# Loading the experts' output weights one expert per chunk or two experts per chunk

**Profile.** One profiled execution on the slowest core, in us unless ns is written; L12 is line 12 of the kernel. 1 busy time (PEld: TensorE's weight loads), 2 busy tenths in 40 slices (PEclk: granted clock), 3 DMA queues, 4 the chain that ended last, 5 costly groups with the idle time before them and its releaser, 6 DMA issues.

```text
span 1090.7 us, 12733 instructions
## 1 busy us (share of the span) xinstructions
PE 975.8 (89%) x4850; PEld 419.7 (38%) x4851; DVE 259.8 (24%) x507; ACT 143.2 (13%) x246; POOL 32.2 (3%) x36
## 2 busy tenths in 40 slices
PE   7898989999998999889987999699978998799967
PEld 5777554333333333233422333233323342233322
DVE  4666261112111212020201220121101220122011
ACT  5466140000000000010101010100001010101000
POOL 2710000000000000000000000000000000000000
PEclk9899989999999999999999999999998999999999
DMA  8656969899999999999999999999999999999995
GB/s 265 192 193 246 397 250 419 332 422 421 421 420 422 421 423 422 422 421 422 421 422 422 422 421 422 423 423 421 422 422 423 421 422 422 423 420 423 422 422 215
DMA packets 68197, 424.87 MB, mean 390 GB/s; under 512 B 8810, under 2 KB 10892, under 8 KB 18924
## 3 DMA queue, kind: packets, MB, share of 16 engines
q1 hardware_dynamic: 68156, 424.54, 95.0%
q10 hardware_dynamic: 16, 0.00, 0.0%
HBM read 423.47 MB, written 1.05 MB: 389 GB/s over the span
## 4 chain that ended last, share of the span: by engine, by line
PE 42%; SPq 24%; DMA 21%; DVE 7%; issue 3%; ACT 3%; DVEq 0%; ACTq 0%
SPq L292 22%; DMA ring<-in_moe_w_in_dram 20%; PE bank L1266 18%; PE bank L1310 12%; PE bank L1151 3%; PE bank L1016 2%; PE bank L1325 2%; PE bank L1216 2%; DVE area L948 2%; DMA ring<-in_w_in_dram 2%; DVE area L946 1%; DVE split_parts L663 1%; PE bank L1283 1%; PE bank L1299 1%; DVE area L942 1%
## 5 line engine op out<-in xcount | busy, mean ns | idle before, releaser
L1266 PE MATMUL bank<-ring,area 128*64 128x512 f32 x2016 | 444.5, 594 | 45.6 <-DMA ring<-in_moe_w_in_dram 44.0
L1266 PEld LDWEIGHTS bank<-ring,area 128*64 128x64 f32 x2016 | 147.3, 137 | 334.5 <-issue 332.6
L1310 PE MATMUL bank<-ring,area 128*64 128x512 f32 x1024 | 233.4, 613 | 1.1 <-DMA ring<-in_moe_w_out_dram 1.1
L1310 PEld LDWEIGHTS bank<-ring,area 128*64 128x64 f32 x1024 | 74.3, 142 | 156.1 <-issue 156.1
L940 DVE TENSOR_SCALAR area<-bank 128x512 f32<-128x512 f32 x32 | 22.1, 692 | 443.2 <-PE bank L1266 443.2
L957 DVE TENSOR_TENSOR acc<-bank,acc 128x512 f32<-128x512 f32 x64 | 39.7, 682 | 293.7 <-PE bank L1325 293.7
L627 ACT ACTIVATE area<-area 128x512 f32<-128x512 f32 x32 | 20.2, 630 | 578.9 <-DVE area L940 578.9
L1016 PE MATMUL bank<-split_parts 128*128 128x512 f32 x288 | 72.3, 412 | 7.5 <-DVE split_parts L663 7.2
L1016 PEld LDWEIGHTS bank<-split_parts 128*128 128x128 f32 x288 | 57.0, 200 | 20.6 <-DVE split_parts L663 4.9
L1325 PE MATMUL bank<-area 128*128 128x512 f32 x128 | 59.2, 605 | 0.0
L1216 PE MATMUL bank<-area 128*128 128x128 bf16 x768 | 46.5, 221 | 12.5 <-DVE area L924 12.5
(11 more groups left out here) (185 smaller groups left out, 371.6 us busy)
## 6 DMA issues: line engine op xcount, KB each, us to landing
ring<-in_moe_w_in_dram SPq DMA_DIRECT2D x252, 1024.0 KB, 26.2
ring<-in_moe_w_out_dram SPq DMA_DIRECT2D x128, 1024.0 KB, 26.2
ring<-in_w_in_dram SPq DMA_DIRECT2D x5, 2048.0 KB, 13.3
ring<-in_w_out_dram SPq DMA_DIRECT2D x2, 2048.0 KB, 8.2
area<-in_moe_w_in_dram SPq DMA_DIRECT2D x4, 1024.0 KB, 10.2
ring<-in_w_in_dram SPq DMA_DIRECT2D x4, 512.0 KB, 7.8
acc<-in_x_dram SPq DMA_DIRECT2D x2, 512.0 KB, 3.8
ring<-in_rel_bias_dram SPq DMA_DIRECT2D x1, 1024.0 KB, 10.7
```

The lines of the kernel that those rows point to most:

```text
L1266: ins = pe.matmul(bank[n][64 * e:64 * e + 64, :], xeT[a][:, k, 64 * e:64 * e + 64], chunk(c + e, first)[:, n * GROUP:(n + 1) * GROUP], sta ...
L1310: ins = pe.matmul(bank[6 + dh][64 * e:64 * e + 64, :], actT[:, k, 64 * e:64 * e + 64], ring[:, (c + e) % RING, f:f + GROUP], start=False, ...
```

**Starting point.**

| what | before |
| --- | --- |
| time, median of 3 runs | 1093.07 us (1092.8 to 1097.66) |
| profiled execution | 1092.8 us, span 1090.7 us |
| TensorE (PE) busy | 975.8 us, 89% of the span |
| VectorE, ScalarE busy | 259.8 us, 143.2 us |
| bytes moved | 424.87 MB, mean 390 GB/s |
| DMA packets | 68197, of them under 8 KB: 18924 |

**Computes.**

```python
x = x + jnp.concatenate([o_gla, o_att], axis=-1) @ w_out
h2 = rms_norm(x, norm2_g).reshape(B * S, D)
...
def expert_block(args):                  # in moe_ffn; e is the block's expert
    xblk, e = args
    hc = xblk @ w_in[e] + b_in[e]        # w_in[e]: 1024 x 2048
    glu, lin = hc[:, :D_FF], hc[:, D_FF:]
    glu = jnp.minimum(glu, SWIGLU_LIMIT)
    lin = jnp.clip(lin, -SWIGLU_LIMIT, SWIGLU_LIMIT)
    act = glu * jax.nn.sigmoid(SWIGLU_ALPHA * glu) * (lin + 1.0)
    return act @ w_out[e] + b_out[e]     # w_out[e]: 1024 x 1024
```

**Modification.** A down-projection chunk now holds the same 128 rows of both experts of the job, row k * 128 + p in partition p, one row of 4 KB from each expert behind the other, in place of two adjacent rows of one expert. The slot's size and the number of chunks stay. `turn` reads contiguous columns. `down` waits for one chunk ahead of each k and counts one chunk as used after each k, where it waited for two and counted two at every second k.

```diff
@@ fill (SyncE) @@
                 else:
-                    rows, e = divmod(r - 2 * KD, 2)
-                    src = moe_w_out[0, bass.ds(quad * EPI + 2 * job + e, 1), 2 * P * rows:2 * P * (rows + 1), :]
-                    src = src.rearrange("a (p b) d -> p a (b d)", b=2)
-                    dst = buf.rearrange("p (a f) -> p a f", a=1)
+                    k = r - 2 * KD
+                    src = moe_w_out[0, bass.ds(quad * EPI + 2 * job, 2), k * P:(k + 1) * P, :]
+                    src = src.rearrange("a p d -> p a d")
+                    dst = buf.rearrange("p (a d) -> p a d", a=2)
                 sp.dma_start(dst, src).then_inc(full, 16)
@@ turn (TensorE) @@
                     for i in range(4):
-                        pair, b = divmod(i, 2)
-                        ins = pe.transpose(bank[4 + hf][:, i * P:(i + 1) * P],
-                                           act_t[:, hf, 2 * P * pair + b:2 * P * (pair + 1):2], ident[:, :])
+                        ins = pe.transpose(bank[4 + hf][:, i * P:(i + 1) * P], act_t[:, hf, i * P:(i + 1) * P], ident[:, :])
@@ down (TensorE) @@
                 for k in range(KD):
-                    rows, b = divmod(k, 2)
-                    c = a * JOB_CHUNKS + 2 * KD + 2 * rows
-                    if b == 0:
-                        arrived(it, c, False)
-                        arrived(it, c + 1, False)
+                    c = a * JOB_CHUNKS + 2 * KD + k
+                    arrived(it, c, False)
                     for dh in range(2):
                         for e in range(2):
-                            f = b * D + dh * GROUP
+                            f = e * D + dh * GROUP
                             ins = pe.matmul(bank[6 + dh][64 * e:64 * e + 64, :], actT[:, k, 64 * e:64 * e + 64],
-                                            ring[:, (c + e) % RING, f:f + GROUP], start=False, stop=(k == KD - 1),
+                                            ring[:, c % RING, f:f + GROUP], start=False, stop=(k == KD - 1),
                                             skip_group_check=True)
-                            if b == 1 and dh == 1 and (e == 0 or k < KD - 1):
-                                ins.then_inc(chunks_used, 1)
                         if k == KD - 1:
 
                             ins.then_inc(y_psum, 1)
+                        elif dh == 1:
+                            ins.then_inc(chunks_used, 1)
```

**Predicted.** The prediction took the DMA engines to bound the expert stream from about 118 us on; 4 KB pieces add 0 to 11 us, 7 us likeliest, with little given back, giving 1100 us, range 1092 to 1112.

**After the run.** The kernel now needs 0.62% more time.

| | before | after |
| --- | --- | --- |
| time, median of 9 runs | 1094.82 us | 1101.9 us |
| ratio after to before | | 1.0062 (95% interval 1.0046 to 1.0079) |
| profiled execution's span | 1090.7 us | 1099.1 us |
| DMA packets, of them under 8 KB | 68197, 18924 | 84581, 51692 |

What follows compares the result with a forecast made beforehand.

Steps and rivals of the forecast that it cites:

- The step on the end of the kernel: Last job: the end is the landing of the last up-projection chunk (1056.63 us before) plus a fixed tail.
- The step on what is given back: TensorE's side: single-chunk waits give little, as the down projection had no wait; contiguous transpose reads save at most tenths of a microsecond.
- The size of the cost per piece: Output weights' loads in 4 KB pieces: 0 to 11 us reach the end, 7 us likeliest, from attention output projection rates.
- that the DMA engines bound everything from about 118 us on: Expert stream, about 118 us to the end: DMA engines bound it, share 1.01 at 422 GB/s over 900 to 1000 us.
- that TensorE waits for the stream in each up projection: Up projections: TensorE catches up with the weight stream in each one and waits; busy 86.67 us of 100.

**Why the prediction was right.**

It said 1100 us, 6.9 us over the kernel before (1093.07 us, median of 3 runs); measured were 1101.9 us against 1094.82 us (medians of 9 runs), +7.1 us (interval of the ratio 1.0046 to 1.0079).

**The cause: the expert stream is bound by its DMA engines, and the change cuts the output weights' transfers from 8 KB into 4 KB pieces, which move at 410 GB/s in place of 422.** Both rates stand side by side in the trace after the change: 410 GB/s in a window with output weights alone, 421 in one with `w_in` alone, both with the engines full. With only the 4 KB pieces taken over (one expert per chunk, waits and counts in pairs as before) the kernel took 1102.33 us, 1.0075 times the kernel before. With 8 KB runs in HBM written to two places of 4 KB in SBUF it took 1102.24 us. So neither the second expert, nor scattered reads, nor the finer waits make the loss. Cutting the `w_in` chunks instead, twice as many, cost 17.3 us; pieces of 2 KB for the output weights ran at 387 GB/s and cost 25.6 us.

**The step on the end of the kernel held.** The prediction took the landing of the last up-projection chunk plus a fixed tail as the end. That chunk's matmuls began 8.63 us later (1056.63 to 1065.26 us), and what follows took 33.84 us against 34.07 us.

**The step on what is given back held.** It counted nothing for waiting on single chunks and next to nothing for contiguous transposes. With 4 KB pieces awaited in pairs TensorE waits 6.3 us in the down projection, with single waits 0.0 us, and the times are 1102.33 and 1101.9 us: no gain that can be measured. The transposes fell from 24.2 us (first line, before) to 22.6 us of busy time over 16 jobs, 0.1 us a job.

```profile
L1283 PE MATMUL bank<-ident,area 128*128 128x128 f32 x128 | 24.2, 314 | 22.6 <-DVE area L948 21.8
```

**The size of the cost per piece was rough.** The prediction read it from windows of 1 us in two short loads of the attention's output projection, which gave 377 to 422 GB/s, mean 407, and a cost of 0 to 11.7 us, and called 7 us likeliest. The low values were not the rate of 4 KB pieces: a long stretch shows 410. By that rate the loss is 134.2 MB / 410 GB/s - 134.2 MB / 422 GB/s = 327.3 - 318.0 = 9.3 us, 15/16 of which is 8.7 us (the output weights of the last of the 16 jobs come behind the last up-projection chunk).

**One step was wrong: that the DMA engines bound everything from about 118 us on.** The trace before, 160 to 200 us, where the first output weights are loaded, and the stretch behind it (last columns: DMA share and GB/s):

```profile
160.00:200.00 40.00, 38.51 (x236) 15.85 (x234) 10.50 (x30) 2.73 (x5) 0.00 (x0) 1.00 0.78 323
...
200.00:300.00 100.00, 95.48 (x474) 35.38 (x471) 18.63 (x42) 6.38 (x11) 0.00 (x0) 0.97 1.01 422
```

And after:

```profile
160.00:200.00 40.00, 38.20 (x235) 15.68 (x234) 11.75 (x35) 2.73 (x5) 0.00 (x0) 1.00 0.82 328
...
200.00:300.00 100.00, 94.90 (x452) 34.41 (x452) 17.31 (x40) 6.16 (x11) 0.00 (x0) 0.97 1.01 412
```

From 160 to 200 us the engines have idle time (share 0.78), and after the change they fill more of it (0.82) with no loss of bytes. From 200 us on they are full, and there the kernel after falls behind: 412 against 422 GB/s, and 417 to 419 against 421 to 422 in the stretches of 100 us up to 1000 us. So the first job's longer transfers can be hidden, and then the output weights of 14 of the 16 jobs reach the end: 14/16 of 9.3 us is 8.1 us. Counted in the same way, without the first job, 15/16 of 18.6 us is 17.4 us with `w_in` cut, and 14/16 of 28.8 us is 25.2 us with pieces of 2 KB. Measured were 7.1 us (interval 5.0 to 8.6), 17.3 us and 25.6 us. That the first job costs nothing is argued from these windows and sums; no run took its loads apart from the others. With it counted, only the change's own sum, 8.7 us, lies outside its interval, and barely.

**It was also wrong that TensorE waits for the stream in each up projection.** All its waits for up-projection chunks before the change lie behind 400 us. This is the line of the waits from 400 to 1090 us (us, times, longest), and the whole kernel has the same 44.0 us:

```profile
PE bank L1266 <- DMA ring<-in_moe_w_in_dram: 44.0, 37, 1.4
```

In the jobs before that TensorE finds its chunks already there. This does not move the end, as the engines are full meanwhile (share 1.01 from 200 to 300 us).

That the forecast came out 0.2 us from the measured loss is in part luck: 7 us was a choice between 0 and 11 us, it stands for about 412 GB/s over 15 jobs (an estimate from 318 us), where the windows show 410 GB/s and the first job may cost nothing.

**What to carry to other kernels.**

When a stream of loads keeps the DMA engines full, as here from 200 us on, its time is set by pieces as well as by bytes: look for the layout in which each partition's piece is one long run on both sides, and let the compute engine take strided operands instead, if it has time to spare. Here a cut on the SBUF side alone cost as much as one in HBM (1102.24 and 1102.33 us). Count the cost only over the part of the kernel in which the engines are full. Take the rate of a piece size from a stretch of 10 us or more in which the queue is full and only that size moves, not from windows of 1 us in a short load.

**What the runs showed of the hardware.**

The cost of a piece was nearly constant from 8 KB down to 2 KB. With 16 engines sharing the rate, one engine moves a piece of 8 KB in 16 x 8192 B / 422 GB/s = 310.6 ns, two of 4 KB in 319.7 ns (410 GB/s), four of 2 KB in 338.7 ns (387 GB/s): 9.1 ns for one added piece and 28.1 ns for three, so about 9 ns each. Taking 9.3 ns off the 8 KB piece leaves 301.3 ns, which is 435 GB/s for 16 engines. All of these are estimates from rounded rates; the 600 us from 400 to 1000 us held 422 GB/s before the change.

The Trainium skill, page "DMA: Bandwidth & Descriptors", section "Why small descriptors are slow (HBM only)", tells of a fixed overhead for each packet, and holds that joining descriptors into one packet is only worth it for descriptors of up to 256 B. The fixed part agrees with these runs in kind (about 9 ns); joining was not tried in any run. For the length of the piece itself the cost does not end at 256 B here: 4 KB in place of 8 KB cost 0.6% of this kernel, and 2 KB 2.5%. The same page of the Trainium skill, section "Specifications", gives 435 GB/s as the ceiling of the fabric. The estimate without the fixed part comes to the same.

Unexpected was how much later the queue took the output weights' loads. The median time from issue to landing of an output chunk fell from 26.2 us to 19.1 us after the change and to 14.1 us with 2 KB pieces, while the issuing instruction itself held SyncE for a median of 2155 ns after in place of 1928 ns. Loads of `w_in`, still in pieces of 8 KB, held it for a median of 1040 ns in place of 1927 ns. The instructions of SyncE that issue output weights, before and after (min/median/max ns):

```profile
L292 SPq DMA_DIRECT2D ring<-in_moe_w_out_dram x128: 327/1928/3397, 162.0 to 1049.5; - x128
```

```profile
L292 SPq DMA_DIRECT2D ring<-in_moe_w_out_dram x128: 367/2155/5904, 163.3 to 1067.3; - x128
```

So with smaller pieces less data lies between issue and landing: 26.2 us at 422 GB/s are about 11 MB, 19.1 us at 418 GB/s about 8 MB (an estimate). No cost of this shows, as the engines stayed full (share 1.02); why the queue holds less was not tried.
